# Gate logits of a GLA head as one product of rounded operands

## The edit

The weights of `w2` come from memory per head, copied eight times over the 128 rows; VectorE rounds them, and in the lower 64 rows puts what the rounding left. The gate input is copied to four groups of 32 rows by a float32 product with a 0/1 matrix `spread`, called after step 13 of slab 2 of the first head in each half. ScalarE rounds the result (`glr_high`), ahead of that head's forget gate, and VectorE puts what the rounding left into the second and the fourth group (`glr_low`). The logits are then one product of rounded operands over 128 rows: each of high and low weights with each of high and low gate input. `glrt_ready` is now given by VectorE after `glr_low`.

```diff
-        w2_sb = sb("w2_sb", [P, NG * P])
-        w2_now = sb("w2_now", [P, P])
+        w2_raw = sb("w2_raw", [P, P])
+        w2_now = sb("w2_now", [P, P], F32R)
...
+            def load_w2(h, m):
+                sp.wait_ge(hv_ready, m + (h * HEADS + NH + 1))
+                sp.dma_start(w2_raw[:, :], ...).then_inc(w2_loaded, 16)
...
-                nc.tensor.matmul(ms_ps[:, :], w2_now[0:2 * RANK, :], glr_t[0:2 * RANK, :],
+                nc.tensor.matmul(ms_ps[:, :], w2_now[:, :], glr_r[:, :],
                                  start=True, stop=True).then_inc(logit_ready, 1)
...
+            def glr_copies(h):
+                pe.wait_ge(spread_ready, P // (2 * RANK))
+                pe.wait_ge(glrt_copied, h + 1)
+                nc.tensor.matmul(ms_ps[:, :], spread[:, :], glr_t[0:2 * RANK, :], start=True, stop=True).then_inc(glr_spread, 1)
...
                 if first:
                     hooks[1][15] = lambda: glr_product(h)
+                    hooks[2][13] = lambda: glr_copies(h)
...
+            def glr_high(h):
+                act.wait_ge(glr_spread, h + 1)
+                nc.scalar.copy(glr_r[:, :], ms_ps[:, :]).then_inc(glrt_hi, 1)
...
                 rec_level(R, 6)
+                if first:
+                    glr_high(h)
                 f_gate(h, n)
...
                 if w2_m is not None:
-                    st.mark(v.tensor_copy(w2_now[0:2 * RANK, :], w2_sb[0:2 * RANK, bass.ds(w2_m * P, P)]))
+                    if not isinstance(w2_m, int) or w2_m > 0:
+                        vec_e.wait_ge(w2_loaded, w2_m * 16)
+                    st.mark(v.tensor_copy(w2_now[:, :], w2_raw[:, :]))
+                    st.wait()
+                    low = slice(P // 2, P)
+                    st.mark(v.tensor_tensor(w2_now[low, :], w2_raw[low, :], w2_now[low, :].bitcast(F32), ALU.subtract))
...
+            def glr_low(h):
+                vec_e.wait_ge(glrt_hi, h + 1)
+                for rows in (slice(32, 64), slice(96, 128)):
+                    ins = v.tensor_tensor(glr_r[rows, :], ms_ps[rows, :], glr_r[rows, :].bitcast(F32), ALU.subtract)
+                    st.mark(ins) if rows.start == 32 else ins.then_inc(glrt_ready, 1)
...
                 mask_level(R, LEVELS - 1)
+                if rec_nb == 2:
+                    glr_low(h)
                 low_weights(s + 4, 0)
```

More of the change, by code:

```diff
@@ L207, in build @@
         r_e0 = sb("r_e", [P, TH])
-        glr_t = sb("glr_t", [P, TH])
+        glr_r, glr_t0 = sb("glr_r", [P, TH], F32R), sb("glr_t", [P, TH])
+        glr_t = glr_t0[:, :]
         x_lv2 = sb("x_lv2", [P, TH])
-        w2_sb = sb("w2_sb", [P, NG * P])
-        w2_now = sb("w2_now", [P, P])
+        w2_raw = sb("w2_raw", [P, P])
+        w2_now = sb("w2_now", [P, P], F32R)
         restart_sb = sb("restart_sb", [P, TH])
@@ L272, in build @@
         r_e = [r_e0[:, :], restart_sb[:, :]]
-        r_h = [glr_t[:, :], state_h[:, 0:TH]]
-        f_r = [state_h[:, TH:2 * TH], glr_t[:, :]]
+        r_h = [glr_t, state_h[:, 0:TH]]
+        f_r = [state_h[:, TH:2 * TH], glr_t]
         e_in = [unit(16), unit(19)]
         e_back = [unit(20), unit(21), unit(18), r_e0[:, :]]
-        t_in = [w2_sb[:, :], glr_t[:, :], unit(16), unit(19)]
+        t_in = [restart_sb[:, :], glr_t, unit(16), unit(19)]
         g_t, g_m = unit(20), unit(21)
@@ L285, in build @@
         glr_all = sb("glr_all", [P, KT * 2 * RANK + P - 2 * RANK], F32R)
+        spread = sb("spread", [2 * RANK, P])
         glr_w = glr_all[:, 0:KT * 2 * RANK].rearrange("p (k n) -> p k n", n=2 * RANK)
@@ L336, in build @@
         glr_ready, glrt_ready, glrw_hi = sem("glr_ready"), sem("glrt_ready"), sem("glrw_hi")
+        glrt_copied, glr_spread, glrt_hi = sem("glrt_copied"), sem("glr_spread"), sem("glrt_hi")
+        spread_ready, w2_loaded = sem("spread_ready"), sem("w2_loaded")
         glrw_ready = sem("glrw_ready")
@@ L471, in load_slab @@
                     sp.dma_start(w_raw[j][:, :], at[j]).then_inc(raw_loaded[j], 16)
+            def load_w2(h, m):
+                sp.wait_ge(hv_ready, m + (h * HEADS + NH + 1))
+                sp.dma_start(w2_raw[:, :], w2[bass.ds(m + 1, 1), :, :].rearrange("o p n -> (o p) n") if not isinstance(m, int)
+                             else w2[(m + 1) % NG]).then_inc(w2_loaded, 16)
             def load_x(h, q):
@@ L501, in _ @@
                 if t == 24:
-                    for dst, src in ((lb_sb[:, :, :], lb_rows), (w2_sb[0:2 * RANK, :], w2),
+                    for dst, src in ((lb_sb[:, :, :], lb_rows), (w2_raw[:, :], w2[0]),
                                      (mask_f32, masks), (restart_sb[:, :], restart)):
@@ L531, in _ @@
                 store_y(h, h * HEADS + (NH - 1), NH - 1, 1)
+                load_w2(h, 0)
                 with sp.Fori(1, NG - 1) as m:
@@ L534, in _ @@
                         load_slab(m * SLABS_G + (base + NH * SLABS_H + j), h)
+                        if j == 2:
+                            load_w2(h, m)
                     store_y(h, m + (h * HEADS + NH - 1), m * 2 + (NH - 2), 2)
@@ L538, in _ @@
                 store_y(h, h * HEADS + (HEADS - 2), 2 * NG + NH - 4, 2)
+                if h == 0:
+                    load_w2(h, NG - 1)
             def load_x_tile(q):
@@ L1089, in glr_copy @@
                 act.wait_ge(glr_ready, h + 1)
-                nc.scalar.copy(glr_t[0:2 * RANK, :], ms_ps[0:2 * RANK, :]).then_inc(glrt_ready, 1)
+                nc.scalar.copy(glr_t[0:2 * RANK, :], ms_ps[0:2 * RANK, :]).then_inc(glrt_copied, 1)
+            def glr_high(h):
+                act.wait_ge(glr_spread, h + 1)
+                nc.scalar.copy(glr_r[:, :], ms_ps[:, :]).then_inc(glrt_hi, 1)
             def hgrn_iteration(h, n, first=False):
@@ L1224, in _ @@
             split_weights(base + 3, 1)
+            glr_high(0)
             f_gate(0, 0)
@@ L1645, in gla_iteration @@
                 sg, sig = m * 3 + sp_no(h, 3 * NH), m * 2 + sig_no(h, 3 * NH)
-                head_constants(r0, m + NH, m)
+                head_constants(r0, m + NH, m + h * NG)
                 zb = rec_nb - 1
@@ L1724, in constants @@
                 st.mark(v.memset(hv_now[:, :], 0.0))
+                vec_e.wait_ge(first_loaded, 16 * 2)
+                for u in range(P // (2 * RANK)):
+                    v.tensor_copy(spread[:, u * 2 * RANK:(u + 1) * 2 * RANK], ident[0:2 * RANK, 0:2 * RANK]).then_inc(spread_ready, 1)
             st.mark(v.memset(sq_sum[:, :], 0.0))
@@ L1764, in _ @@
             decay_sum(0, 0)
+            glr_low(0)
             low_weights(s_in(0) + 4, 0)
@@ L2060 @@
         "w_glr": w_in[:, -RANK:].reshape(KT, P, RANK).transpose(1, 0, 2).reshape(P, KT * RANK),
-        "w2": np.concatenate([a["gla_gate_w2"][0]] * 2, axis=0),
+        "w2": np.concatenate([a["gla_gate_w2"][0].reshape(RANK, NG, P).transpose(1, 0, 2)] * 8, axis=1),
         "vec": vec,
```

## The computation

```python
proj = u @ w_in[i]
hq, hf, hi, hz, gq, gk, gv, gz, glr = jnp.split(proj, offsets, axis=-1)
...
gate_logit = glr.astype(jnp.float32) @ gla_gate_w2[i].astype(jnp.float32) + gla_gate_b[i]
log_a = jax.nn.log_sigmoid(gate_logit) / GLA_GATE_TAU
```

## The kernel as it stood

| what | value |
|---|---|
| median of the runs | 2217.81 us (2217.2 to 2218.64) |
| the profiled execution: time, span | 2218.9 us, 2217.0 us |
| granted clock of TensorE, mean | 0.993 |
| TensorE busy | 2186.7 us, 99% of the span |
| VectorE, ScalarE busy | 1511.5 us, 1013.5 us (68%, 46%) |
| chain that ended last | TensorE 93%, VectorE 3%, DMA 2%, ScalarE 1% |
| gate-logit product (L819) | 16 records of 640 ns mean, 9.0 us in all, from 512.1 to 1477.4 us |
| TensorE product of rounded operands, 128x512 (L697) | 390 ns mean, one started every 0.227 us |
| first head, first half: slab 3 starts | 99.09 us |
| first head, second half: slab 3 starts, readout in it starts | 829.71 us, 831.08 us |

### One profiled run, no edit

How to read it: one execution, slowest core, us unless ns; L and a number is a source line. 1 busy time by engine, 2 the same in 40 slices (tenths; PEclk the granted TensorE clock), 3 DMA queues, 4 the chain that set the end, 5 groups by cost and what they waited for, 6 DMA issues and landing times.

```text
span 2217.0 us, 30443 instructions
## 1 busy us (share of the span) xinstructions
PE 2186.7 (99%) x10382; PEld 1823.8 (82%) x10382; DVE 1511.5 (68%) x2981; ACT 1013.5 (46%) x1749; POOL 96.3 (4%) x148
## 2 busy tenths in 40 slices
PE   9999999999999999999999999999999999999996
PEld 7888888888888888888888888888788888887885
DVE  6567777775666577676677565557567777778885
ACT  6455445444334354444544333435354345546553
POOL 1001101100000000000000000000110000000000
PEclk9999999999999999999999999999999999999998
DMA  8535665654422212232333444335486543333442
GB/s 298 203 100 156 168 176 172 175 163 146 120 93 85 98 64 86 98 110 85 109 101 112 163 151 123 104 99 149 152 275 229 178 163 110 118 119 118 156 157 104
DMA packets 96829, 309.79 MB, mean 140 GB/s; under 512 B 11216, under 2 KB 11472, under 8 KB 95984
## 3 DMA queue, kind: packets, MB, share of 16 engines
q1 hardware_dynamic: 85104, 247.96, 32.4%
q0 software_dynamic: 11648, 60.83, 10.7%
HBM read 283.58 MB, written 75.50 MB: 162 GB/s over the span
## 4 chain that ended last, share of the span: by engine, by line
PE 93%; DVE 3%; DMA 2%; ACT 1%; issue 1%; POOL 0%; DVEq 0%; SPq 0%; ACTq 0%
PE acc L695 26%; PE acc L697 26%; PE acc L696 26%; PE lv L788 3%; DMA w_raw<-in_slabs 1%; PE so L797 1%; PE so L777 1%; PE so L800 1%; PE ms L697 1%; PE tr L697 1%; PE tr L695 1%; PE ms L696 1%; PE ms L695 1%; PE tr L696 1%; PE ms L766 1%; DVE sq_sum L1740 1%
## 5 line engine op out<-in xcount | busy, mean ns | idle before, releaser
L695 PE MATMUL acc<-act_hi,w_lo 128*128 128x512 f32 x2656 | 1067.5, 402 | 8.7 <-DVE feat L1822 4.5
L697 PE MATMUL acc<-act_hi,w_hi 128*128 128x512 f32 x2656 | 1036.9, 390 | 0.0
L696 PE MATMUL acc<-act_lo,w_hi 128*128 128x512 f32 x2656 | 1036.8, 390 | 0.0
L695 PEld LDWEIGHTS acc<-act_hi,w_lo 128*128 128x128 f32 x2656 | 500.7, 189 | 113.3 <-issue 9.2
L697 PEld LDWEIGHTS acc<-act_hi,w_hi 128*128 128x128 f32 x2656 | 499.6, 188 | 106.2
L696 PEld LDWEIGHTS acc<-act_lo,w_hi 128*128 128x128 f32 x2656 | 500.9, 189 | 96.1 <-issue 1.7
L969 ACT CAST w_hi<-w_raw 128x1024 fp32r<-128x1024 f32 x348 | 351.3, 1047 | 458.1 <-PE acc L697 375.9
L1409 DVE TENSOR_TENSOR w_lo<-w_raw,w_hi 128x1024 fp32r<-128x1024 f32 x348 | 411.6, 1220 | 101.0 <-ACT w_hi L969 98.4
L1048 ACT ACTIVATE work<-work 128x512 f32<-128x512 f32 x120 | 75.7, 630 | 148.2 <-DVE work L1475 147.5
L983 ACT ACTIVATE work<-work 128x512 f32<-128x512 f32 x95 | 60.1, 632 | 138.3 <-DVE work L1455 138.3
L1489 DVE COPY_PREDICATED work<-mask_sb,lv 128x256 f32<-128x256 uint8 x168 | 88.7, 528 | 7.3
(11 more groups left out here) (299 smaller groups left out, 2151.3 us busy)
## 6 DMA issues: line engine op xcount, KB each, us to landing
w_raw<-in_slabs SPq DMA_DIRECT2D x316, 512.0 KB, 4.4
w_sums<-in_slabs POOLq DMA_DIRECT2D x48, 512.0 KB, 7.0
w_raw<-w_sums SPq DMA_DIRECT2D x32, 512.0 KB, 4.3
work<-e_scratch SPq DMA_DIRECT2D x56, 256.0 KB, 2.7
t_sums<-y_scratch POOLq DMA_DIRECT2D x24, 512.0 KB, 6.8
feat<-in_x_feat SPq DMA_DIRECT2D x8, 1024.0 KB, 12.0
e_scratch<-work SPq DMA_DIRECT2D x32, 256.0 KB, 6.2
w_sums<-w_sums POOLq DMA_DIRECT2D x16, 512.0 KB, 3.9
```

Source lines behind the costliest of these rows:

```text
L695: nc.tensor.matmul(ps, lhs_lo, rhs_hi, start=start, stop=False)
L696: nc.tensor.matmul(ps, lhs_hi, rhs_lo, start=False, stop=False)
L697: return nc.tensor.matmul(ps, lhs_hi, rhs_hi, start=False, stop=stop)
```

## Timing with the edit

The edit hardly moved the run time (+0.21%).

The changed kernel took 2221.32 us in the median of 20 runs (2215.01 to 2227.17), the kernel before 2217.24 us in 20 runs (2213.45 to 2219.15). The ratio is 1.0021, with a 95% interval of 1.0014 to 1.0027: some 4.6 us slower by the ratio, between 3 and 6, and 4.1 us by the medians. The spread of the runs doubled, from 5.7 to 12.2 us.

The account below looks back on a forecast made before the run. TensorE was taken to bound the kernel, with next to no idle time. The terms -8.2 + 2.5 + 3.1 + 3.1 + 2.1 summed to +2.6 us, giving 2220.5 us, range 2215 to 2227.

Parts of the forecast that it names:

- no change: Whole kernel: time within 0.2% of before, the gain about eaten up, 2220.5 us; chance 0.5.
- slower by over 0.2%: Whole kernel: time more than 0.2% above the kernel before; chance 0.37.
- The logit products save 1.03 us each, 8.2 us in all: TensorE's stream: eight gate-logit products in rounded operands take 0.23 us each instead of about 1.26, saving 8.2 us.
- The two copy products cost 1.26 us each: TensorE's stream: two added 32-row float32 products copy the gate input to the groups, adding 2.5 us.
- TensorE waits 3.1 us in each half for the bank, and 2.1 us more in the second half for the last mask: First head of each half: late forget gate delays slab 3 by 3.1 us; second half's readout waits 2.1 us more.
- The extra work in the GLA heads finds slack: GLA heads: the added VectorE work per head and its load fit into idle time, adding nothing to the sum.
- The clock stays at full in the likeliest case: TensorE behind the new waits: no clock loss counted in the +2.6 us sum.
- the way to slower: Behind the two new waits: granted clock falls, some 5 us at half rate after each, another 5 us, 2225.5 us.

## Review

### Why the prediction came near, and where it fell short

The forecast was no change, 2220.5 us in a range of 2215 to 2227, with slower by over 0.2% as the second likeliest case; measured were 2221.32 us and a ratio of 1.0021 (1.0014 to 1.0027), an interval with that border inside it. The time came nearer than the working: +2.6 us was forecast on a kernel before of 2217.81 us and +4.1 us measured on one of 2217.24 us, and that base, lower by 0.6 us, is luck.

The main cause of the outcome is ScalarE's order of work. It rounds the copied gate input before it starts the forget gate of the first head, and the copy comes from TensorE only near the end of slab 2; so the gate, which had been done long before, ends late, and TensorE waits for the bank that the gate frees. With the gate put ahead of the rounding and nothing else changed the kernel took 2210.5 us, 10.8 us less than with the change as it was made, and 0.9967 (0.9954 to 0.998) of the time before.

- *The logit products save 1.03 us each, 8.2 us in all.* Right: a product now takes one place of 0.23 us in TensorE's stream, where it took 1.26. With the copies kept and the logits as before, the kernel took 2230.34 us, 9.0 us above the changed kernel, and 7.0 us above the changed kernel's time in another session.
- *The two copy products cost 1.26 us each.* Right: 1.37 us between the products around one, and the next late by 0.11 us, as for a float32 logit product before.
- *TensorE waits 3.1 us in each half for the bank, and 2.1 us more in the second half for the last mask.* Right in cause and place, a little large in size: 2.95, 2.95 and 1.91 us.
- *The extra work in the GLA heads finds slack.* Nearly: one level product in the first GLA head waits 1.0 us for VectorE, once in the execution. The wait is gone where `w2` is not rounded; by what way the rounding causes it is open. No other new wait of TensorE stands in these heads.
- *The clock stays at full in the likeliest case; its fall after the waits was only the way to slower.* This step failed: the sum had no term for it. In the profiled execution the granted clock stood at 0.50, its level of 1.2 GHz, for 6 us behind the first wait, and products started 0.43 us apart in place of 0.23; behind the second wait it stayed at full. With the copies kept and the logits as before, it held behind the first wait and fell only behind the readout's in the second half. Fifteen products took 6.40 us at the lower level, and 3.53 us behind the same wait where the clock held: this fall cost some 2.9 us. In another execution of the changed kernel the same fifteen took 5.15 us, a cost of 1.6. The prediction's way to slower had 2.5 us for each of two falls, but a fall does not come behind every wait. Over the 20 runs the mean granted clock was 0.9929, against 0.9940 in 16 runs of the kernel before in another session; 0.0011 of 2217 us is an average loss of 2.4 us, an estimate from these numbers. Side by side on one chip it was 0.9924 against 0.9942, which gives 3.8 us.

Summed up with what was measured: -8.2 for the logits, +2.5 for the copies, +5.9 and +1.9 for the waits, +1.0 for the level product and +2.4 for the clock make +5.5 us, inside the measured +3 to +6. Without the clock's term it would be +3.1, at the very edge. The clock's term is an average over runs and the waits are from one execution, so the sum is an estimate.

That the idle time makes the clock fall was shown by filling it: with unused products in the three waits, which let no later work start earlier, the mean clock rose from 0.9924 to 0.9946 and the median time fell from 2223.32 to 2218.33 us on the same chip (by the means 3.7 us, 1.9 to 5.5). The Trainium skill, in "TensorE: Matmul & The Clock Gate", Part 1 ("The HAM clock gate"), says of the clock that "the default state is throttled, and activity releases the throttle", and gives 1.2 and 2.4 GHz as its two states for an idle and a busy TensorE; the trace agrees with 0.50 in the granted clock and a spacing that goes from 0.227 to 0.427 us.

What stays open: why the clock falls behind one of two equal waits and not behind the other, and why for longer in one execution than in another. The runs show all of these outcomes, and the rows shown here do not tell them apart.

### What to carry to other kernels

An engine that follows a fixed order makes everything behind a wait as late as the wait: before a step that waits for a late product is put into ScalarE's list, look at what stands behind it and who needs that next. Here two swapped calls are the difference between 4 us lost and 7 us gained. In a kernel whose TensorE is 99% busy, price a new wait at more than its length: the products behind it may run at half the clock, as they did here behind some of these waits.

### What the runs showed of the hardware

- A wait of 2.95 us in a stream of products was followed by 6 us at half the granted clock in one half of an execution and by none in the other. In the kernel before, a wait of 2.45 us near 40 us was followed by a fall as well. The run times went with the clock: among the 20 runs of the changed kernel the one with a mean clock of 0.996 took 2215.01 us, the one with 0.990 took 2227.17 us.
- Unused products put where TensorE would have sat idle (13 in each half and 8 more in the second, 7.7 us of them) made the kernel faster than leaving it idle, by 5.0 us in the medians and 3.7 us in the means.
- A float32 product of 32 rows by 512 columns costs the stream 1.26 us, a product of rounded operands of 128 rows by 512 columns 0.23 us: four times the rows, and less than a fifth of the time.
